# Summing modulation columns over partition halves: a product with a two-column selector in place of a transpose and a reduction

### Which function is being tuned?

```python
def ada_in(h, g, m, j):
    xn = rms_norm(h, g)
    return (xn * (1.0 + m[:, j, 1][:, None]) + m[:, j, 0][:, None]).astype(h.dtype)

def gated_residual(h, m, j, y, w):
    return h + (w * m[:, j, 2][:, None] * y).astype(h.dtype)

# m is silu(c) @ w_mod + b_mod, of each layer, for c and for c_ctx
```

### What does the change do?

GpSimd makes a tile half_ones of 128 partitions by 2 columns: column 0 is one in partitions 0 to 63, column 1 in partitions 64 to 127, zero elsewhere. In `add_partitions` each transpose of a 128 by 128 part of macc becomes a product of the same part (still the stationary operand) with half_ones, which leaves two columns in PSUM in place of 128, the sums over either half. In `take_mod` the reduction and its tile msum are gone, and the addition of the bias reads the columns from PSUM. TensorE waits once, ahead of the first such product, for the memsets of half_ones.

```diff
-        msum = keep("msum", [P, 2, 2, 2])
+        half_ones = keep("half_ones", [P, 2])
...
             pool.dma_start(hot[:, :], A["consts"][0:33, C_HOT:C_HOT + 512]).then_inc(small_in, 16)
+            pool.memset(half_ones[:, :], 0.0).then_inc(pool_ready, 1)
+            for r in range(2):
+                pool.wait_ge(pool_ready, 6 + r)
+                pool.memset(half_ones[64 * r:64 * r + 64, r:r + 1], 1.0).then_inc(pool_ready, 1)
+            pool.wait_ge(pool_ready, 8)
...
                 dve.wait_ge(mod_made, i + 1)
-                nv_ = 2 if b < MODC else 1
-                rows = aux[i % 2][:, 0:P * nv_].rearrange("p (v c n) -> p v c n", v=nv_, c=2)
-                if i >= 2:
-                    dve.wait_ge(mod_taken, i - 1)
-                chain(dve.tensor_reduce(msum[:, i % 2, 0:nv_, :], rows, AX.X, ALU.add))
                 if b < MODC:
-                    dve.tensor_tensor(mod[:, 2 * b:2 * b + 2, :], msum[:, i % 2, :, :].rearrange("p v c -> p c v"),
+                    dve.tensor_tensor(mod[:, 2 * b:2 * b + 2, :], aux[i % 2][:, 0:4].rearrange("p (v c) -> p c v", v=2),
                                       v[:, c:c + 2].unsqueeze(2).to_broadcast([P, 2, 2]), ALU.add).then_inc(mod_taken, 1)
                 else:
-                    dve.tensor_tensor(mod[:, 2 * b:2 * b + 2, 0], msum[:, i % 2, 0, :], v[:, c:c + 2],
+                    dve.tensor_tensor(mod[:, 2 * b:2 * b + 2, 0], aux[i % 2][:, 0:2], v[:, c:c + 2],
                                       ALU.add).then_inc(mod_taken, 1)
...
                 i = b - MOD0
+                if b == MOD0:
+                    pe.wait_ge(pool_ready, 8)
                 pe.wait_ge(mod_folded, 2 * i + 2)
...
                 for v in range(nv_):
-                    ins = pe.transpose(aux[i % 2][:, P * v:P * v + P], macc[:, i % 2, v, 0:P], ident)
+                    ins = pe.matmul(aux[i % 2][:, 2 * v:2 * v + 2], macc[:, i % 2, v, 0:P], half_ones[:, :],
+                                    start=True, stop=True)
                 ins.then_inc(mod_made, 1)
```

### Where does the old version spend its time?

One profiled execution on the slowest core, in us unless ns is written; L12 is line 12 of the kernel. 1 busy time (PEld: TensorE's weight loads), 2 busy tenths in 40 slices (PEclk: granted clock), 3 DMA queues, 4 the chain that ended last, 5 costly groups with the idle time before them and its releaser, 6 DMA issues.

```text
span 2991.1 us, 45895 instructions
## 1 busy us (share of the span) xinstructions
PE 2916.8 (98%) x18671; PEld 2618.4 (88%) x18671; DVE 1900.5 (64%) x3568; ACT 1173.7 (39%) x2023; POOL 168.9 (6%) x199
## 2 busy tenths in 40 slices
PE   6999999999999999999999998999999999999998
PEld 4888889888888888988889778999899999899998
DVE  5689893543567867866566445556666656656764
ACT  3322234333342222332224435444545544454543
POOL 2000010000010000100001100000002001001100
PEclk8999999999999999999999999999999999999999
DMA  7446552212235554545544325656345554435552
GB/s 237 140 154 189 149 183 71 92 49 92 64 115 150 162 159 143 146 146 164 162 131 155 92 68 138 181 170 182 92 135 170 185 183 138 135 106 169 167 181 91
DMA packets 509291, 421.39 MB, mean 141 GB/s; under 512 B 18267, under 2 KB 505995, under 8 KB 509081
## 3 DMA queue, kind: packets, MB, share of 16 engines
q1 hardware_dynamic: 506040, 412.33, 45.3%
q0 software_dynamic: 3040, 6.13, 0.8%
HBM read 417.30 MB, written 1.12 MB: 140 GB/s over the span
## 4 chain that ended last, share of the span: by engine, by line
PE 92%; DVE 5%; ACT 2%; issue 1%; DMA 0%; SPq 0%; DVEq 0%; ACTq 0%
PE gemm L2213 83%; DVE w_low L1508 1%; PE aux L2541 1%; PE aux L2384 1%; PE aux L2380 1%; PE aux L2433 1%; DVE macc L1468 1%; PE aux L2130 1%; PE aux L2564 1%; ACT w_high L1012 1%; PE aux L2405 1%; PE gemm L2464 1%; PE aux L2157 0%; PE aux L2176 0%; ACT pexp L1195 0%
## 5 line engine op out<-in xcount | busy, mean ns | idle before, releaser
L1508 DVE TENSOR_TENSOR w_low<-raw,w_high 128x1024 fp32r<-128x1024 f32 (+2 forms) x720 | 767.4, 1108 | 268.1 <-ACT w_high L1012 267.0
L1012 ACT ACTIVATE w_high<-raw 128x1024 fp32r<-128x1024 f32 (+2 forms) x720 | 647.7, 948 | 502.8 <-PE gemm L2213 347.4
L2213 PE MATMUL gemm<-xh,w_high 128*128 128x512 f32 (+1 forms) x1904 | 683.0, 359 | 9.3 <-DVE xl L1546 6.8
L2213 PE MATMUL gemm<-xh,w_low 128*128 128x512 f32 (+1 forms) x1904 | 676.1, 355 | 0.0
L2213 PE MATMUL gemm<-xl,w_high 128*128 128x512 f32 (+1 forms) x1904 | 676.0, 355 | 0.0
L2213 PEld LDWEIGHTS gemm<-xh,w_high 128*128 128x128 f32 x1904 | 362.4, 190 | 58.7 <-issue 10.0
L2213 PEld LDWEIGHTS gemm<-xh,w_low 128*128 128x128 f32 x1904 | 362.5, 190 | 50.0
L2213 PEld LDWEIGHTS gemm<-xl,w_high 128*128 128x128 f32 x1904 | 362.8, 191 | 48.5 <-issue 0.2
L2213 PE MATMUL gemm<-yh,w_high 128*128 128x256 f32 x1216 | 352.1, 290 | 10.3 <-DVE yl L1571 6.8
L2213 PE MATMUL gemm<-yl,w_high 128*128 128x256 f32 x1216 | 346.9, 285 | 0.0
L2213 PE MATMUL gemm<-yh,w_low 128*128 128x256 f32 x1216 | 346.9, 285 | 0.0
(11 more groups left out here) (343 smaller groups left out, 4253.5 us busy)
## 6 DMA issues: line engine op xcount, KB each, us to landing
raw<-in_ffn_w_in SPq DMA_DIRECT2D x176, 512.0 KB, 5.3
raw<-in_w_mod SPq DMA_DIRECT2D x72, 1024.0 KB, 5.2
raw<-in_w_in SPq DMA_DIRECT2D x50, 1024.0 KB, 5.3
raw<-in_w_up SPq DMA_DIRECT2D x32, 1024.0 KB, 5.4
raw<-in_w_down SPq DMA_DIRECT2D x32, 1024.0 KB, 5.3
raw<-in_ffn_w_out SPq DMA_DIRECT2D x32, 768.0 KB, 4.6
raw<-in_ret_w_in SPq DMA_DIRECT2D x24, 1024.0 KB, 5.3
raw<-in_ffn_w_out SPq DMA_DIRECT2D x32, 640.0 KB, 4.3
```

Source lines behind the costliest of these rows:

```text
L1012: act.activation(wh[i % SPL][:, a:b], raw[slot_of["w", i]][:, a:b], ACT.Copy).then_inc(w_high, 1)
L1508: dve.tensor_tensor(wl[slot][:, a:b], raw[slot][:, a:b], wh[i % SPL][:, a:b].bitcast(F32), ALU.subtract).then_inc(w_low, 1)
L2213: ins = pe.matmul(out, l_, r_, start=first and j == 0, stop=last and j == 2)
```

### How long did it take before?

| | |
|---|---|
| median of three runs | 2992.23 us |
| profiled execution, its own time | 2992.92 us |
| its span | 2991.1 us |
| TensorE (PE) busy | 2916.8 us, 98% |
| weight loads (PEld) busy | 2618.4 us, 88% |
| VectorE (DVE) busy | 1900.5 us, 64% |
| ScalarE (ACT) busy | 1173.7 us, 39% |
| GpSimd (POOL) busy | 168.9 us, 6% |
| chain that ended last | PE 92%, DVE 5%, ACT 2% |

### What was predicted before the run?

TensorE was taken as the bound, busy 889.87 of 900 us between 60 and 960 us. 2992.2 minus 0.5 (VectorE) plus 0 (TensorE) gave about 2991.8 us, range 2988.5 to 2995.0.

### Faster or slower?

The kernel now needs 0.52% more time.

| | before | after |
|---|---|---|
| median | 2992.57 us | 3009.01 us (3008.06 to 3009.08) |
| ratio after to before | | 1.0052, 95% interval 1.0035 to 1.0070 |
| span of the profiled execution | 2991.1 us | 3005.8 us |
| PE instructions | 18671 | 18787 |
| VectorE busy | 1900.5 us | 1871.1 us |

The change made the kernel slower by half a per cent, 16.4 us by the medians and 14.7 us by the spans of the profiled executions. VectorE lost 29.4 us of work and TensorE gained 116 instructions, although the diff exchanges one call for one call.

What follows compares the result with a forecast made beforehand.

Steps and rivals of the forecast that it cites:

- 0.11 us each, or 0.22 a pair: TensorE, sums over partitions: price of the new one-column fp32 products, from four taking 0.45 us; transposes cost 0.23 a pair.
- difference 0 within 2 us: TensorE, 50 pairs and 16 singles: about 13 us either way, so the exchange of transposes for products changes nothing.
- The saving on VectorE is slack, with 0 to 1 us back: VectorE loses 66 reductions, 25.75 us; nearly all slack, as TensorE rarely waits for it; 0 to 1 us back.
- The memsets, the added wait and the bias addition from PSUM cost nothing: Three memsets, behind issues ending at 4.3 us, are needed at 36.7; the 161 ns addition reads PSUM, nearly all slack.
- the few tens of ns more that were allowed for: VectorE's remaining small addition, 161 ns: reading PSUM makes it perhaps a few tens of ns slower.
- The way to slower that was named: TensorE: fp32 weight load 192 ns against 139; 53 ns exposed 116 times adds 6.1 us, giving 2998.4; slower 0.06.

### Why was the prediction wrong: one float32 product is two instructions?

**The main cause.** Each of the 116 transposes was one instruction with one weight load; each float32 product that replaced it is executed as two. On a TensorE without gaps each such short instruction costs about 0.11 us by the starts of the products beside it, for two columns as for 128. A pair of calls costs 0.46 us in place of 0.23, a single 0.23 in place of 0.12; over 50 pairs and 16 singles that is 50 x 0.23 + 16 x 0.11 = 13.3 us, of 14.7 us between the two spans (16.4 us between the medians, 3009.01 and 2992.57). Most of the rest is a stretch at the lower clock level, 0.9 us net, which is told below. With the transpose alone put back, which leaves out the sum over the 64 partial sums, the kernel took 2993.69 us beside 2994.34 of the one before. With every transpose of the kernel before issued twice it took 3007.85 us. With the product in float32r, which is one instruction, and no tile moved, it took 2994.33 us beside 2993.28.

**The step that failed** was the price of the new form on TensorE, "0.11 us each, or 0.22 a pair", from which came "difference 0 within 2 us"; a pair measured 0.46 us. I took four rows of one-column products for four calls. They were two: the helper that issues them runs over two token tiles, and the trace lists two instructions for each. The spacing was read rightly, 0.45 us for four instructions; the unit was wrong by a factor of two. The profile before held the evidence:
```profile
1240.34 0.50 PE L2141 MATMUL aux<-ones,sq 128*128 128x1 f32 x4
...
L2464 PE MATMUL gemm<-raw,sc x96: 377/379/635, 12.9 to 58.8; 128*2 128x256 f32 x96
...
44.94 3.61 PE L2464 MATMUL gemm<-raw,sc 128*2 128x256 f32 x16
48.48 0.60 PE L2475 MATMUL gemm<-cst,mrow 2*128 2x2 f32 x4
```
The products of the start-up at L2464 are six blocks of eight calls, 48, and are listed as x96, while the transposes, two for each of 50 blocks and one for each of 16, are listed as exactly 116. Counting one loop against its row would have given 0.45 us a pair and a forecast near 3005 us.

The Trainium skill, "FP8 and Floating Point Precision", section "TensorE Precision Notes", says that true FP32 takes four passes through the array. The trace is close to that: sixteen instructions of L2464, 256 columns each, take 3.54 us from 44.94 to 48.48 us at a granted clock of 1.00, that is 0.44 us for each of eight calls, where a float32r product of 256 columns comes every 0.120 us, 3.7 times as often.

With two columns the time is that of the number of instructions: four of the product cost 0.46 us, four transposes 0.45.

**The saving on VectorE is slack, with 0 to 1 us back: right.** The change took 26 us of reductions off VectorE. With them gone and the transposes kept, one wait of 0.4 us for w_low near 419 us was gone as well and TensorE was 0.45 us earlier from there on; nothing else came back. With transposes kept and the reductions gone the ratio to the kernel before was 0.9998 (0.9989 to 1.0008).

**The memsets, the added wait and the bias addition from PSUM cost nothing: right.** The same run holds them all. With two vectors the addition took 161 to 163 ns from SBUF before and, by the medians, 161 to 163 ns from PSUM in the changed kernel and in that run: not the few tens of ns more that were allowed for.

**The way to slower that was named was not the one that occurred.** It was the longer weight load, 192 ns in place of 139, exposed each time, for 6.1 us. The one-pass product has the long load, 188 ns; with it, and no tile moved, the sums over partitions cost 0.03 us more a pair, 1.5 us in the whole kernel. So the long load is a quarter of what was named, and in the changed kernel about 1 us of the loss (an estimate: a pair grew by 0.25 us there and by 0.23 us with every transpose issued twice). The lists of loads and products overlap, so their durations are not prices.

**A smaller part** of the loss was not foreseen at all: 0.9 us net around 847 us, where after a wait of 2.3 us some eight products run at steps of 0.43 us, the 1.2 GHz level, and before they did not. Seven traces can be compared at this place. The kernel with doubled transposes and two kernels in which an added small tile moved all later ones on by 32 bytes show such a stretch too; the kernel before, the one with transposes kept and the one-pass one in the same place do not. The four that show it come out of the wait at 845.9 us or later, the three that do not at 840.9 us or earlier, but the fall itself comes anywhere from 847 to 859 us. What puts it there is open; I did not try it.

### What carries over to other kernels?

Before pricing a replacement from rows of its kind, divide the row's count by the calls of the source loop: a float32 product of TensorE here is two instructions, a transpose or a float32r product one. On a TensorE that has no gaps, a short operation cost its number of instructions times 0.11 to 0.12 us by its neighbours (up to 0.14 with the products behind it that come late), not its columns; cutting 128 columns to two bought nothing. Work taken from an engine that has slack is worth only the waits that end at it, here 0.45 us for 26, so it can't pay for 116 extra instructions on the engine that bounds.

### What did the runs show of the hardware that I had not expected?

Moving the tiles behind one small tile on by 32 bytes changed the pace of the float32r products at the full clock: from 0.227 to 0.233 us with 512 columns and from 0.120 to 0.117 us with 256. Two kernels with the shift agree (the float32 selector with a pad, and the float32r selector with a tile of its own), and the five without it agree with each other. In most products the moving operand is the activations, which lie behind that tile, and the loaded one the weights, which lie in front. But the products with the two roles exchanged, 256 columns of weights moving, change as well, from 0.120 to 0.118 us, so a moved moving operand is not the only way to the effect. The 256-column products that load only 64 columns go the other way, from 0.113 to 0.119 us. Which tile matters, and why the forms go opposite ways, is open and was not tried. In this kernel the two nearly cancel: 26 us lost up to 1605 us, 22 us won back behind it. An experiment that adds a small tile has to hold the place of the others, or it measures two things.
